# Projecting blocks 0 and 1 in turn per third of the weights in a hybrid RWKV-7 and MLA encoder step on eight cores

## The chip, the cores and the metric

The kernel runs on all eight cores of one Trainium2 chip, one program with different data per core. A core has TensorE (matmuls), VectorE (DVE in the views), ScalarE (ACT), GpSimd (POOL), SyncE (SP, which issues most transfers here) and 16 DMA engines. The time is the device time in microseconds of the slowest core; lower is better. Core `c` owns block `c` of 128 prompt positions and one sample request of 16 tokens. Since the RWKV recurrence is sequential, every core computes the state over a window of 16 meta rows and eight blocks of 128 rows, of which the last is its own (a core with fewer prompt rows before its own has zero rows in front).

## The reference, cut to what matters

One layer: layer norm, one combined projection, RWKV-7 time mixing and latent attention side by side, output projection, MLP. The part that the change touches is the projection with its token shift, and what the time mixing takes from it:

```python
def _project(xn, shift_prev, w_in, mu_shift):
    p = jnp.einsum('bld,dc->blc', xn, w_in)
    pr, pm = p[..., :C_RWKV], p[..., C_RWKV:]
    prev = jnp.concatenate([shift_prev.astype(pr.dtype), pr[:, :-1]], axis=1)
    return pr + mu_shift * (prev - pr), pm, pr[:, -1:]
...
    def step(S, inp):
        r_t, w_t, k_t, v_t, kk_t, a_t = inp
        sa = jnp.einsum('bhij,bhj->bhi', S, -kk_t)
        S = S * w_t[..., None, :] + sa[..., :, None] * (kk_t * a_t)[..., None, :] + v_t[..., :, None] * k_t[..., None, :]
        return S, jnp.einsum('bhij,bhj->bhi', S, r_t)
...
def _mla_latent(pm, kv_norm_g, cos, sin):
    c = _rmsnorm(pm[..., Q_LORA:Q_LORA + KV_LORA], kv_norm_g)
    kr = _rope(pm[..., Q_LORA + KV_LORA:], cos[None], sin[None])
    return c, kr
```

`c` and `kr` (latent rows and rotary keys) of the meta rows, of the own block and of the sample are outputs.

## The kernel before, in words

The program has three phases: `phase_mix(..., late=False)`, the prefix, which projects blocks 0 to 8 and carries the RWKV state through them; `phase_mix(..., late=True)`, the own block's and the sample's outputs; and `phase_mlp`. Block 0 (`u == 0`) holds the 16 meta rows and, from row 32 on, the 16 sample rows. Blocks 1 to 8 have 128 rows each.

The projection is done in single precision by three products of rounded parts. Both the normalised, transposed rows and the weights are split into a rounded high part and the remainder (`hT_hi`, `hT_lo`; `w_hi`, `w_lo`). The 1,440 columns come in three thirds of 480 (`CH`); a step `("project", u, v)` is third `v // 3`, and `v % 3` is high rows by high weights, low rows by high weights, or high rows by low weights, eight matmuls each. I call one such step a part, so a block has nine. ScalarE evacuates a third (`L940`, scaled by `keep`). Each third of the weights is loaded as two halves into `w_raw`; ScalarE makes the high part (a copy, `L940` with output `e_wh`), and VectorE or, for halves 1 and 3, GpSimd the low one (`low_half`, L614).

The order of everything is a hand-written list of steps (`prefix_schedule`, `prefix_iteration`, `late_schedule`). Every engine walks the same list and does its share of each step in that order, so an engine's queue is in list order and a step that waits holds all steps behind it on that engine. The stretches between the semaphore waits are not reordered.

A block's chain in the list: `latent` (ScalarE squares, VectorE norms, GpSimd rotates), `shift` (SyncE copies the previous rows into `prev` by DMA, then `now += mu * (prev - now)`; keys and rates on VectorE at L1213 to L1216, the 512 value columns on GpSimd at L1407 to L1410), `lora`, `key_squares`, `turn_latent`, `turn_lora` (ScalarE tanh at L1000, small transposes on TensorE at L711 and L622), `key_norm`, `lora_up`, `decay` (L729), `keys`, `products`, `turn_b`, `turn_kt`. Then, one iteration later, `grams` (L635), the inversion by Newton steps `newton_t` and `newton_x` (L653 on TensorE, L1292 on VectorE), and the scan over the state. An iteration `i` does the inversion and scan of block `i`, the chain of block `i + 1` (`m`), projects block `i + 2` (`f`) between the Newton steps, and normalises and transposes block `i + 3` (`t`; `ln`, `ln_out` at L1196 and L1197, `turn_h` at L684). Iteration -1 is block 0's chain alone, with block 1's parts ahead of its transposes.

In the last prefix iterations the own columns of the weights (`w_own`) are loaded in four quarters by `load_own` and split by `split_own` (ScalarE, VectorE L1181), for `project_own`. SyncE's share of step `latent` of blocks 0, 8 and 9 stores `c` and `kr` and waits for them first. `begin_masks` (L1150, L1154) fills the identity patterns that the grams need; it may run only when the weights' raw halves, which share its memory, have been read.

## Time and profile before

| | us |
|---|---|
| median of three runs | 855.7 |
| lowest, highest | 854.79, 856.83 |
| the profiled execution, time | 854.14 |
| its span on core 1, the slowest | 852.3 |
| spans of the eight cores | 836.8 to 852.3 |
| mean granted TensorE clock of core 1 | 0.885 |
| TensorE busy, share of the span | 735.9 us, 86% |
| VectorE busy | 489.6 us, 57% |
| ScalarE busy | 286.8 us, 34% |
| GpSimd busy | 154.0 us, 18% |

The page shows busy time by engine, the span in 40 slices, and groups of instructions. Times in the timeline count from the span's start. A timeline row merges like instructions in a row: `x8` is eight of them, and the second number is the time from the start of the first to the end of the last. In brackets stands the engine's idle time before it and what ended it. The granted clock is 1.00 for 2.4 GHz and 0.50 for 1.2 GHz. The prefix phase runs to about 453 us, the late phase to about 655, the MLP to the end.

### The profile page before, as it was taken

To read this page: it belongs to the slowest core of one execution; us is meant where nothing else is said; L and a number is where in the kernel's file an instruction comes from. 1 tells how busy PE (TensorE), PEld (TensorE's weight loads), DVE (VectorE), ACT (ScalarE), POOL (GpSimd) and SP (SyncE) were. 2 spreads that over 40 slices of the span, in tenths; PEclk is the share of its full clock that TensorE was granted. 3 is DMA by queue.
4 is the path that set the end of the run, shared out by engine and by line. 5 is a ranking of instruction groups with operands and counts; after the bars stand their busy time and mean duration, and the time that the engine had idled before them with its cause. 6 is when DMAs were issued, how large, how long until landed. Compare 5 with 4: busy or idle time off the path is not lost. (4 is left out here: it accounts for less than half of the span.)

```text
span 852.3 us, 19241 instructions; the slowest of 8 cores (836.8 to 852.3 us)
## 1 busy us (share of the span) xinstructions
PE 735.9 (86%) x8267; PEld 576.6 (68%) x8267; DVE 489.6 (57%) x906; ACT 286.8 (34%) x540; POOL 154.0 (18%) x148
## 2 busy tenths in 40 slices
PE   5697989999999999997697869897985949999993
PEld 2275777777777777775376547574754839999993
DVE  6666746666667666645632562343252676886556
ACT  4313313324232333233323222232233605765440
POOL 1212302021212120200200160110100003772000
PEclk9896979999999999999798885577879767999997
DMA  8611010000101001311204400300003974988800
GB/s 266 172 35 53 2 49 7 26 31 4 53 3 54 7 26 51 83 48 45 91 2 111 118 2 2 99 1 2 2 1 111 277 221 117 268 271 244 285 3 28
DMA packets 40765, 69.63 MB, mean 82 GB/s; under 512 B 4084, under 2 KB 30772, under 8 KB 40680
## 3 DMA queue, kind: packets, MB, share of 16 engines
q1 hardware_dynamic: 40020, 68.06, 26.9%
q8 instruction: 66, 1.08, 0.5%
q10 hardware_dynamic: 660, 0.34, 0.1%
q14 instruction: 19, 0.16, 0.1%
HBM read 62.03 MB, written 1.25 MB: 74 GB/s over the span
## 5 line engine op out<-in xcount | busy, mean ns | idle before, releaser
L653 PEld LDWEIGHTS e_R<-k_work 64*64 64x64 f32 (+1 forms) x2336 | 74.6, 134 | 33.7 <-issue 18.6
L653 PE MATMUL e_R<-k_work 64*64 64x64 f32 (+1 forms) x2336 | 84.7, 220 | 7.9 <-DVE k_work L1292 7.1
L1642 PE MATMUL c_b<-c_xT,c_w_hi 128*128 128x288 f32 x320 | 84.1, 357 | 2.3 <-DVE c_xT L1768 1.2
L1643 PE MATMUL c_b<-c_xT,c_w_lo 128*128 128x144 f32 x320 | 75.7, 236 | 0.0
L940 ACT ACTIVATE k_work<-e_R 128x512 f32<-128x512 f32 (+4 forms) x74 | 38.0, 538 | 90.4 <-PE e_R L653 83.6
L1642 PEld LDWEIGHTS c_b<-c_xT,c_w_hi 128*128 128x128 f32 x320 | 63.6, 199 | 2.8 <-issue 2.8
L1643 PEld LDWEIGHTS c_b<-c_xT,c_w_lo 128*128 128x128 f32 x320 | 64.7, 202 | 0.0
L662 PE MATMUL e_wide<-e_wh,e_hT_hi 128*128 128x480 f32 (+1 forms) x216 | 58.5, 415 | 7.0 <-ACT e_wh L940 4.7
L1642 PE MATMUL c_b<-c_hid,c_w_hi 128*128 128x288 f32 x256 | 62.6, 340 | 1.7 <-POOL c_hid L1844 1.7
L1844 POOL TENSOR_TENSOR c_hid<-k_work,c_hid 128x144 fp32r<-128x144 f32 x32 | 45.3, 1434 | 91.9 <-ACT c_hid L1732 91.8
L662 PE MATMUL e_wide<-e_wl,e_hT_hi 128*128 128x480 f32 (+1 forms) x216 | 56.5, 405 | 5.1 <-DVE e_wl L614 4.4
L1643 PE MATMUL c_b<-c_hid,c_w_lo 128*128 128x144 f32 x256 | 58.8, 230 | 0.0
L662 PE MATMUL e_wide<-e_wh,e_hT_lo 128*128 128x480 f32 (+1 forms) x216 | 57.5, 411 | 0.0
L1292 DVE SCALAR_TENSOR_TENSOR k_work<-e_R,k_const 128x512 f32<-128x512 f32 (+1 forms) x38 | 24.9, 656 | 50.8 <-PE e_R L653 50.6
L662 PEld LDWEIGHTS e_wide<-e_wh,e_hT_hi 128*128 128x128 f32 (+1 forms) x216 | 39.2, 192 | 17.8 <-issue 5.1
L1642 PEld LDWEIGHTS c_b<-c_hid,c_w_hi 128*128 128x128 f32 x256 | 48.1, 188 | 1.9 <-issue 1.9
L1643 PEld LDWEIGHTS c_b<-c_hid,c_w_lo 128*128 128x128 f32 x256 | 48.9, 191 | 0.0
L662 PEld LDWEIGHTS e_wide<-e_wl,e_hT_hi 128*128 128x128 f32 (+1 forms) x216 | 38.7, 188 | 14.5 <-DVE e_wl L614 4.9
L662 PEld LDWEIGHTS e_wide<-e_wh,e_hT_lo 128*128 128x128 f32 (+1 forms) x216 | 40.2, 194 | 9.6 <-issue 1.6
L1773 DVE TENSOR_TENSOR c_w_lo<-k_work,c_w_hi 128x2048 fp32r<-128x2048 f32 x12 | 27.5, 2293 | 15.0 <-ACT c_w_hi L1724 15.0
L1299 DVE COPY k_work<-e_R 64x256 f32<-64x256 f32 (+1 forms) x30 | 12.6, 421 | 33.9 <-PE e_R L795 33.7
L940 ACT ACTIVATE k_rows<-e_wide,e_keep 128x480 f32<-128x480 f32 (+1 forms) x18 | 11.9, 661 | 59.6 <-PE e_wide L662 59.6
(400 smaller groups left out, 1419.1 us busy)
## 6 DMA issues: line engine op xcount, KB each, us to landing
k_work<-w_up SPq DMA_DIRECT2D x6, 1024.0 KB, 12.6
k_work<-w_down SPq DMA_DIRECT2D x6, 1024.0 KB, 6.5
k_work<-w_all SPq DMA_DIRECT2D x5, 960.0 KB, 13.6
e_own_raw<-w_own SPq DMA_DIRECT2D x4, 1024.0 KB, 9.1
k_front<-w_up SPq DMA_DIRECT2D x3, 1024.0 KB, 6.9
k_rows<-w_up SPq DMA_DIRECT2D x3, 1024.0 KB, 6.7
k_ln<-w_down SPq DMA_DIRECT2D x3, 1024.0 KB, 6.5
k_cT<-w_down SPq DMA_DIRECT2D x3, 1024.0 KB, 6.4
```

The source lines that it names most:

```text
L653: last = pe.matmul(bank[C, CHUNK * h:CHUNK * h + m], lhs[C, h, 0:m], rhs[C, h, 0:m], start=True, stop=True)
L662: last = pe.matmul(bank[0:rows, 0:cols.stop - cols.start], lhs[:, k, 0:rows], rhs[:, k, cols], start=a == 0 and k == 0, stop=a == 2 and k ...
L940: copy = lambda out, in_, **more: act.activation(out, in_, ACT.Copy, **more)
L1292: J.taken(dve.scalar_tensor_tensor(F[0:n, :, 0:m], heads(bank[0:n, :])[:, :, 0:m], -1.0, twice_c[0:n, 0:m].unsqueeze(1).to_broadcast([n, H ...
L1299: last = dve.tensor_copy(by_pair(SA[R, :])[:, g], by_pair(bank[out_rows(n, v, g), :])[:, g])
L1642: pe.matmul(bank[:, 0:2 * MINE], hi, x_.rearrange("p a n -> p (a n)"), start=first, stop=False, skip_group_check=True)
L1643: return pe.matmul(bank[:, 0:MINE], lo, x_[:, 0, :], start=False, stop=last, skip_group_check=True)
L1773: dve.tensor_tensor(shaped(w_lo[q % SPLIT], q), shaped(raw[q % RAW], q), shaped(w_hi[q % SPLIT], q).bitcast(F32), ALU.subtract).then_inc(S ...
L1844: pool.tensor_tensor(hid[:, f, 1, :], act_out[f % 3][:, :], hid[:, f, 0, :].bitcast(F32), ALU.subtract)\
```

## The change

1. Block 1 is normalised and transposed ahead of all weight halves. Then for each third: its two halves are split, then block 0's three parts and block 1's three parts follow.
2. Block 2's norm, transposes and parts 0 to 5 move into iteration -1, between the steps of block 0's chain; parts 6 to 8 stay in iteration 0.
3. `masks` becomes a step of its own behind block 0's `products`.
4. The value shift moves from GpSimd to VectorE, as step `shift_v` behind `key_squares`, in the late phase too.
5. SyncE's latent and rotary key stores move from step `latent` to `turn_lora`.
6. The sample rows' transposed parts are no longer copied for themselves: `hTs` becomes a part of a block 0 buffer `hT0`, and block 0 no longer shares `hT`. Block 2's rows are loaded, and the sample rows stored, ahead of the small constant loads.

```diff
-        return ([(n, m, None) for n in ("latent", "shift")] + [("project", f, v) for v in range(9)]
-                + [(n, m, None) for n in ("lora", "key_squares", "turn_latent", "turn_lora", "key_norm", "lora_up", "decay", "keys",
-                                          "products", "turn_b", "turn_kt")] + [("ln", t, None), ("ln_out", t, None)]
-                + [("turn_h", t, 0), ("turn_h", t, 1)])
+        own, parts = (lambda *names: [(n, m, None) for n in names]), (lambda *vs: [("project", t, v) for v in vs])
+        return (own("latent", "shift") + [("ln", t, None), ("ln_out", t, None), ("turn_h", t, 0), ("turn_h", t, 1)] + parts(0)
+                + own("lora", "key_squares", "shift_v", "turn_latent", "turn_lora") + parts(1) + own("key_norm", "lora_up") + parts(2)
+                + own("decay", "keys") + parts(3, 4) + own("products", "masks", "turn_b", "turn_kt") + parts(5))
...
     def project(v):
-        if 0 <= f <= OWN:
+        if i == 0 and v % 3 == 1:
+            steps.append(("project", f, 6 + v // 3))
+        if i > 0 and f <= OWN:
             steps.append(("project", f, v))
...
-    steps = [("rows", 0, None)] + ln(0) + turn(0) + ln(1) + splits(0, 1, 2) + [("project", 0, v) for v in range(3)]
-    steps += splits(3, 4) + [("project", 0, v) for v in range(3, 6)] + splits(5) + [("project", 0, v) for v in range(6, 9)]
-    steps += turn(1) + ln(2)
+    steps = [("rows", 0, None)] + ln(0) + turn(0) + ln(1) + turn(1)
+    for ch in range(N_CH):
+        steps += splits(2 * ch, 2 * ch + 1) + [("project", u, 3 * ch + part) for u in range(2) for part in range(3)]
...
+                if s == "masks":
+                    dve.wait_ge(S("const_landed"), 16)
+                    begin_masks()
...
+                if s == "shift_v":
+                    d, now = prev[0:n, V_:V_ + W], p_[0:n, V_:V_ + W]
+                    step(dve.tensor_tensor(d, d, now, ALU.subtract))
+                    step(dve.tensor_tensor(d, d, K["mu"][0:n, V_:V_ + W], ALU.mult))
+                    dve.tensor_tensor(now, now, d, ALU.add).then_inc(S("v_shifted"), 1)
...
-                if s == "shift":
-                    wait_prepared(pool, "prev_landed", u, 48)
-                    wait_p(pool, u)
-                    d, now = prev[0:n, V_:V_ + W], p_[0:n, V_:V_ + W]
-                    step(pool.tensor_tensor(d, d, now, ALU.subtract))
-                    step(pool.tensor_tensor(d, d, K["mu"][0:n, V_:V_ + W], ALU.mult))
-                    wait_rows_kept(pool, u)
-                    pool.tensor_tensor(now, now, d, ALU.add).then_inc(S("v_shifted"), 1)
...
+                    sp.wait_ge(S("h_ready"), 1)
+                    sp.dma_start(io["h_sample"], x[0][SMP_ROW:SMP_ROW + DEC_T, :]).then_inc(S("h_s_stored"), 16)
+                    load_x(2)
...
-                if s == "latent" and u in (0, OWN, SMP):
+                if s == "turn_lora" and u in (0, OWN, SMP):
                     wait_prepared(sp, "c_ready", u)
```

ScalarE at the start, behind block 0's transposed rows. `e_wh0` to `e_wh2` are the high parts of the three thirds, `k_rows` and `e_p1` here the projected rows of blocks 0 and 1, and `k_work<-k_rows 16x256` block 0's square for the latent norm. Before:

```order
L940 ACTIVATE e_wh0<-k_work 128x1920 x2
L940 ACTIVATE e_wh1<-k_work 128x1920
L940 ACTIVATE k_rows<-e_wide,e_keep 48x480
L940 ACTIVATE e_wh1<-k_work 128x1920
L940 ACTIVATE e_wh2<-k_work 128x1920
L940 ACTIVATE k_rows<-e_wide,e_keep 48x480
L940 ACTIVATE e_wh2<-k_cT 128x1920
L940 ACTIVATE k_rows<-e_wide,e_keep 48x480
L940 ACTIVATE e_hT_hi<-e_wide 128x512 x2
L986 ACTIVATE k_work<-k_rows 16x256
L940 ACTIVATE e_p1<-e_wide,e_keep 128x480 x3
```

After:

```order
L943 ACTIVATE e_hT_hi<-e_wide 128x512 x2
L943 ACTIVATE e_wh0<-k_work 128x1920 x2
L943 ACTIVATE k_rows<-e_wide,e_keep 48x480
L943 ACTIVATE e_p1<-e_wide,e_keep 128x480
L943 ACTIVATE e_wh1<-k_work 128x1920 x2
L943 ACTIVATE k_rows<-e_wide,e_keep 48x480
L943 ACTIVATE e_p1<-e_wide,e_keep 128x480
L943 ACTIVATE e_wh2<-k_work 128x1920
L943 ACTIVATE e_wh2<-k_cT 128x1920
L943 ACTIVATE k_rows<-e_wide,e_keep 48x480
L943 ACTIVATE e_p1<-e_wide,e_keep 128x480
L988 ACTIVATE k_work<-k_rows 16x256
```

The transposed block 1 (`e_hT_hi 128x512 x2`) now stands ahead of all weight halves. The evacuations of blocks 0 and 1 stand between the thirds, and the last of block 1 ahead of block 0's square.

TensorE behind block 1's last part. `L711`/`L714`, `L622`/`L625` are block 0's small transposes, `L724`/`L727` its lora products, `L729`/`L732` its decay sums, `L684`/`L687` block 2's transposes, `e_wide<-e_wh` and `e_wide<-e_wl` the parts. Before:

```order
L711 MATMUL e_R0<-k_const,k_work 128x16 x2
L712 MATMUL e_R0<-k_const,k_work 32x16
L622 MATMUL e_R1<-k_const,k_work 64x16
L622 MATMUL e_R1<-k_const,k_rows 64x16
L724 MATMUL e_R2<-k_front,k_work 16x512
L724 MATMUL e_R3<-k_front,k_work 16x512
L729 MATMUL e_R0<-k_work,k_const 16x512
L732 MATMUL e_R1<-k_ind,k_work 128x2 x4
L622 MATMUL e_R2<-k_const,k_work 128x16 x4
L622 MATMUL e_R3<-k_const,k_work 128x16 x4
L622 MATMUL e_R0<-k_const,k_work 128x16 x4
L684 MATMUL e_wide<-k_const,k_h 128x128 x8
```

After:

```order
L687 MATMUL e_wide<-k_const,k_h 128x128 x8
L665 MATMUL e_wide<-e_wh0,e_hT_hi 128x480 x8
L714 MATMUL e_R0<-k_const,k_work 128x16 x2
L715 MATMUL e_R0<-k_const,k_work 32x16
L625 MATMUL e_R1<-k_const,k_work 64x16
L625 MATMUL e_R1<-k_const,k_rows 64x16
L665 MATMUL e_wide<-e_wh0,e_hT_lo 128x480 x8
L727 MATMUL e_R2<-k_front,k_work 16x512
L727 MATMUL e_R3<-k_front,k_work 16x512
L665 MATMUL e_wide<-e_wl0,e_hT_hi 128x480 x8
L732 MATMUL e_R0<-k_work,k_const 16x512
L735 MATMUL e_R1<-k_ind,k_work 128x2 x4
```

Block 2's transposes and its part 0 now stand ahead of block 0's small transposes, and further parts between the steps of its chain: one ahead of the lora products, one ahead of the decay sums; behind the last row here follow its parts 3 and 4, ahead of block 0's last transposes.

SyncE at the last block of the prefix. `e_own_raw` are the quarters of the own weights, `o_lat8` the latent store, `k_work<-k_rows` the shift's rows. Before:

```order
L1465 DMA e_own_raw0<-w_own 128x8x256
L1465 DMA e_own_raw1<-w_own 128x8x256
L1550 DMA o_lat8<-k_work 128x256
L1552 DMA o_rope8<-k_work 128x32
L1478 DMA k_work<-k_rows 112x1152
L1478 DMA k_work<-k_rows 15x1152
L1481 DMA k_work<-scratch_carry 1x1152
L1487 DMA o_shift<-k_rows 1x1152
L1465 DMA e_own_raw0<-w_own 128x8x256
L1465 DMA e_own_raw1<-w_own 128x8x256
```

After:

```order
L1466 DMA e_own_raw0<-w_own 128x8x256
L1466 DMA e_own_raw1<-w_own 128x8x256
L1479 DMA k_work<-k_rows 112x1152
L1479 DMA k_work<-k_rows 15x1152
L1482 DMA k_work<-scratch_carry 1x1152
L1488 DMA o_shift<-k_rows 1x1152
L1466 DMA e_own_raw0<-w_own 128x8x256
L1551 DMA o_lat8<-k_work 128x256
L1553 DMA o_rope8<-k_work 128x32
L1466 DMA e_own_raw1<-w_own 128x8x256
```

The shift's copies and the third quarter's load now stand ahead of the latent store.

## Rows read from the trace of the kernel before

**Rows 1.** windows: stretch, us, busy us (x instructions) by engine, PEclk, DMA share, GB/s

```profile
72.00:78.00 6.00, 3.14 (x20) 2.91 (x21) 4.86 (x7) 1.86 (x6) 3.45 (x5) 0.50 0.00 0
...
84.00:90.00 6.00, 6.00 (x49) 4.49 (x49) 4.17 (x4) 0.27 (x1) 3.76 (x3) 0.74 0.11 32
...
166.00:210.00 44.00, 42.69 (x688) 33.72 (x688) 29.46 (x62) 13.78 (x29) 8.26 (x9) 1.00 0.09 27
```

**Rows 2.** timeline, 15 to 30 us: start us, us, engine line operation [idle before]

```profile
15.07 5.19 ACT L940 ACTIVATE e_wh<-k_work 128x1920 fp32r<-128x1920 f32 x3
...
18.65 4.29 POOL L614 TENSOR_TENSOR e_wl<-k_work,e_wh 128x1920 fp32r<-128x1920 f32 x1 [18.20 <-ACT e_wh L940]
...
18.79 5.23 DVE L1196 SCALAR_TENSOR_TENSOR k_x<-k_x,e_mv,k_ln 128x1024 f32<-128x1024 f32 x1
...
25.26 4.22 DVE L614 TENSOR_TENSOR e_wl<-k_work,e_wh 128x1920 fp32r<-128x1920 f32 x2
```

**Rows 3.** timeline, 48 to 66 us, VectorE, SyncE queue and TensorE

```profile
48.55 0.68 DVE L1186 BATCH_NORM_STATS2 e_st<-k_h 128x6 f32<-128x512 f32 x1
...
48.73 2.86 PE L662 MATMUL e_wide<-e_wh,e_hT_hi 128*128 128x480 f32 x8 [1.46 <-DVE e_hT_lo L1207]
...
53.03 1.28 DVE L1197 SCALAR_TENSOR_TENSOR k_h<-k_h,e_sd,k_ln 128x1024 f32<-128x1024 f32 x1
...
56.11 0.34 SPq L1550 DMA_DIRECT2D o_lat<-k_work  x1
...
59.03 1.90 PE L662 MATMUL e_wide<-e_wl,e_hT_hi 128*128 128x480 f32 x8
...
64.23 1.90 PE L662 MATMUL e_wide<-e_wl,e_hT_hi 128*128 128x480 f32 x8
```

**Rows 4.** timeline, 44 to 85 us: masks, block 0's chain, block 2's first part

```profile
44.27 1.79 DVE L1154 COPY k_work<-k_const 64x512 f32<-64x512 f32 x4
...
66.06 0.29 PE L711 MATMUL e_R<-k_const,k_work 16*128 16x16 f32 x2
...
71.71 0.68 DVE L1252 TENSOR_TENSOR k_work<-e_R,k_work 16x512 f32<-16x512 f32 x1 [1.10 <-PE e_R L729]
...
76.87 0.23 DVE L1267 COPY k_work<-e_R 128x64 f32<-128x64 f32 x1
...
77.82 1.97 PE L684 MATMUL e_wide<-k_const,k_h 128*128 128x128 f32 x8
...
79.72 0.83 PE L635 MATMUL e_R<-k_work 64*16 64x16 f32 x48
...
81.24 3.54 PE L662 MATMUL e_wide<-e_wh,e_hT_hi 128*128 128x480 f32 x8 [0.70 <-issue]
```

**Rows 5.** timeline, 86 to 124 us: shift, block 2's last part, block 1's grams

```profile
86.04 0.82 DVE L1213 TENSOR_TENSOR k_work<-k_work,e_p 128x640 f32<-128x640 f32 x1 [0.41 <-DMA k_work<-scratch_carry]
...
86.90 1.79 DVE L1214 TENSOR_TENSOR k_work<-k_work,k_front 128x640 f32<-128x640 f32 x1
...
117.48 3.57 PE L662 MATMUL e_wide<-e_wl,e_hT_hi 128*128 128x480 f32 x8
...
122.45 1.63 PE L635 MATMUL e_R<-k_work 64*64 64x64 f32 x96
```

**Rows 6.** waits of TensorE, 125 to 345 us (us in total, times, longest)

```profile
PE e_R L622 <- ACT k_work L1000: 2.0, 3, 1.1
```

**Rows 7.** timeline, 352 us: a Newton step of TensorE

```profile
352.13 1.15 PE L653 MATMUL e_R<-k_work 64*64 64x64 f32 x32 [1.23 <-DVE k_work L1292]
```

**Rows 8.** timeline, 401 to 412 us: the last block of the prefix

```profile
401.28 1.03 SPq L1465 DMA_DIRECT2D e_own_raw<-w_own  x2
...
403.83 0.60 ACT L940 ACTIVATE k_rows<-e_wide 128x512 f32<-128x512 f32 x1 [1.43 <-PE e_wide L662]
...
409.24 1.91 ACT L940 ACTIVATE e_own_hi<-e_own_raw 128x2048 fp32r<-128x2048 f32 x1 [4.81 <-DMA e_own_raw<-w_own]
...
411.35 0.42 PE L622 MATMUL e_R<-k_const,k_work 128*64 128x128 f32 x1 [5.78 <-ACT k_work L1000]
```

32 lines of the change are left out of this document (14 added, 18 removed).

## The prediction

> **What bounds the kernel now.** The first view to read is the busy time by stretches [rows 1]. From 72 to 78 us TensorE works 3.14 of 6 us and its granted clock is 0.50, the lower of its two levels (1.2 GHz): this is block 0 (the 16 meta rows and the 16 sample rows), whose chain runs alone. From 166 to 210 us TensorE is busy 42.69 of 44 us at 1.00 (2.4 GHz). So ordinary blocks are bound by TensorE's amount of work, and the start is bound by chains of small steps that wait for one another. The change rearranges the start, so the timeline of the start is the second view, read engine by engine, and the waits of the later blocks are the third. I price each stage against the profiled execution (854.14 us), which is 1.6 us under the median of the three runs (855.7); the difference that comes out is then put on the median.
>
> **Stage A, the weights arrive and blocks 0 and 1 are projected.** Now ScalarE starts on the first weight half at 15.07 and takes 1.73 us for each [rows 2]. VectorE's first pass over block 1's rows should take 1.28 us as its like in [rows 3], but takes 5.23, because GpSimd's 4.29 us low half began 0.14 us ahead of it [rows 2]. TensorE's last part of block 1 ends at 66.1 [rows 3]. After the change block 1's transposes stand ahead of the first weight half on ScalarE and TensorE. VectorE has the statistics at 18.8 as now, two passes of 1.28 lead to 21.4 (GpSimd is idle then, so 3.95 us of that stall go), and transposes with their copies take 2.0 [rows 4], so ScalarE is free at about 23.5, 8.4 us later than now. Halves 0 and 1 are rounded at 25.2 and 27.0. The low half on GpSimd (4.29, after VectorE's 2.1 for half 0 has ended at 27.3) lands at 31.6, block 0's third part ends at 32.5, and block 1's three parts at 1.73 each (three in 5.2, the distance of the two rows in [rows 3]) at 37.7.
>
> Now comes what the diff hides: ScalarE is an in-order queue, and the two evacuations of this third stand ahead of the next two halves. Halves 2 and 3 are therefore ready at 40.1 and 41.9, with TensorE idle from 37.7. The same pattern gives 46.6 for GpSimd's next low half, 52.7 for block 1's second third, and 55.1 and 56.9 for the last two halves. VectorE makes both last low halves by 59.3, and the end is about 66.5. So interleaving by thirds wins nothing (+0.4, taken as +0.5). Each pause ahead of a third may also drop the clock. After a wait of 1.46 us the part that starts at 48.73 takes 2.86 instead of 1.90 [rows 3], and one that runs wholly at the lower level takes 3.54 [rows 4]. One such fall costs 1.7 (3.54 - 1.90); I take one, bounds none and three. **Stage A: +2.2** (-1 to +6).
>
> **Stage B, block 0's chain up to its grams.** Now the grams start at 79.72 [rows 4], 13.6 us after the projections ended, because the latent norm, the shift and block 2's layer norm were all done under block 1's projection. After the change three things join the chain. ScalarE evacuates block 1's last third ahead of block 0's square. An evacuation of 512 columns takes 0.60 [rows 8]; with the square of 256 columns, which I estimate at half a microsecond from it, and the hand-over this is 1.3. VectorE then does the latent norm (1.8: from 54.31 to the store at 56.11, which waited for it, [rows 3]), the shift (three operations of 0.82 [rows 5], 2.5), and block 2's norm, 5.8 (48.55 to 54.31, [rows 3]), and TensorE cannot go on before it, since transposes and one part of block 2 are queued ahead of block 0's small transposes. These cost 3.4 (77.82 to 81.24) and 3.5 (cold) [rows 4]. From the small transposes to the decay sums is 5.65 now (66.06 to 71.71, [rows 4]); two more parts are inserted there, 2.6 and 1.8 (clock rising), of which 1.9 fall into waits that exist. That is 8.1. From 71.71 to the copy's end at 77.10 is 5.4 [rows 4], and the masks are now in front of that copy: 1.79 [rows 4] and a fill of the same width, some 0.5. The parts 3 and 4 lie under these (3.5 beside 4.5), block 2's part 5 under the masks. Sum: 1.3 + 1.8 + 2.5 + 5.8 + 3.4 + 3.5 + 8.1 + 5.4 + 2.3 = 34.1, where now 13.6 stand. **Stage B: +20.5** (16 if the clock is up again early, 23 if parts 3 and 4 run at the low level and show).
>
> **Stage C, block 0's inversion with block 1's chain.** Now it takes 42.7 us from 79.72 to 122.45 [rows 4 and 5], with all nine parts of block 2 in it; three are left. What six parts of about 2 us are worth is the question. The chain starts when block 1's shift does, at 86.04, 6.3 us after the grams, set by a transfer behind a block load of 512 KB. After the change the load is long done, and VectorE's own queue (masking copies, latent norm) lets it go 4.3 us after the grams: -2.0. The shift: its second operation takes 1.79 beside GpSimd's value shift, 0.82 alone [rows 5]; two such go, -2.0. Parts 3 and 4 delay the lora steps by 1.2, which goes. Part 8 of 3.57 us stands alone on the path near the end [rows 5]: -3.4. The other parts lie under VectorE's 10 us from decay sums to the last copy, which remains with the norm of block 3 in it. **Stage C: -8.6** (-6 to -17).
>
> **The later blocks.** The value shift (three operations of 512 columns, 2.1 us) moves to VectorE, behind the key squares, where VectorE idles 3.35 us before its next Newton step; its cover in a block is thus sufficient. TensorE's waits for the lora step, 2.0 in three blocks [rows 6], go, and so does one of 1.23 [rows 7], when GpSimd's shift met VectorE's latent norm. **-3.2** (0 to -5). The remaining waits (five of 0.6) belong to the norm and stay.
>
> The Trainium skill, page "GPSIMD Engine Reference", section 8, says that GpSimd shares its memory interfaces with VectorE and that operations with two SBUF inputs contend. The case shows more, a full stop until the other's operation ends (5.23 against 1.28). By contention at half speed the shift would lose about a third less than here, and this term and the shift's share of stage C would be some 1.5 us smaller together.
>
> **The last block.** SyncE's order is the point. Now block 8's latent store stands ahead of its shift and of own-weight load 2, which goes at 401.28 and makes ScalarE wait until 409.24; TensorE waits 5.78 us for the lora step behind it [rows 8]. Afterwards the store is behind both. The load can go when the first own low half is done (about 392), so the data is no longer last: ScalarE's evacuation at 403.83 to 404.43 is. The rounding moves from 409.24 to 404.4. **-4.8** (-2 to -6).
>
> **The late phase.** VectorE gets the three operations of the sample shift, 2.1 us at most, ahead of the reduction of block 8's second head's scores. Either TensorE's scores are later than that anyway (0) or all of it shows (2.1); VectorE has some wait there, so I take **+0.5**.
>
> **Sum:** +2.2 + 20.5 - 8.6 - 3.2 - 4.8 + 0.5 = +6.6, or 860.7 for the profiled execution and **862.3** on the median.
>
> **Rivals.** (1) The start is bound by TensorE's amount, not by chains. For it: TensorE is busy all 6 us from 84 to 90 [rows 1]. Against it: the same stretch's clock is 0.74, and the busy time there is parts filling waits. Then all six parts count, with the clock up: of the nine, some 23.5 us in total, three at 2.0 remain, so stage C gives -17.4. That is 8.8 better, **853.5, faster than before**. It decides once the six parts are on the path for more than 15.2 us.
> (2) The clock falls ahead of every third, and parts 3 and 4 show: 2 x 1.7 + 1.8 = +5.2, **867.5**. For it: a wait of 1.46 us stands ahead of the slow part at 48.73 [rows 3]; against it: each third has over 10 us of dense work behind it.
>
> The Trainium skill's page "TensorE: Matmul & The Clock Gate", section on HAM oscillation, describes a loop in which every burst after a wait begins at the low clock; by that rule this rival would be the likelier of the two, and no row of the present start shows three such bursts.
>
> (3) The last block keeps its wait, because its own-weight load is late for another reason (the queue, or low half 0): +4.8, **867.1**.
> (4) Order without effect: the schedule's order on TensorE and ScalarE does change (the rows of the change show it), so "nothing changes" would need gains to cancel, stage B at +14: **856**.
>
> **Chances.** Forecast 0.48, rival 1 0.22, rival 2 0.16, rival 3 0.07, rival 4 0.07. About 0.2% (1.7 us) is what a measurement of this kernel can tell from no change. Rival 1 lies around that bound, so I give 0.17 of it to faster and 0.05 to same; with rival 4: faster 0.18, same 0.12, slower 0.70. The range 853.5 to 868 takes in the rivals' values.
>
> **What would show it.** Right: the first weight product starts near 25 us; pauses near 38 and 53; the last part of block 1 at 66 to 69; TensorE nearly idle for 11 us after it; block 0's grams at 99 to 103; block 1's grams at 133 to 137; no wait of 5.8 at the last block. Wrong: grams of block 0 before 95 (the norm of block 2 is not in the path), or those of block 1 less than 27 us behind (rival 1).

## The result, and the profile after

The changed kernel is **slower**. Its four executions have a median of 872.4 us (864.1 to 898.7), against 856.3 for the four of before; the ratio of the two is 1.0146, interval 1.0097 to 1.0194. (In the execution of 898.7 one die ran at a lower granted clock than the other; the ratio leaves it out, the median does not.) In a second measurement with more executions the ratio was 1.0113 (1.0085 to 1.0141), with a median of 865.2. Forecast were 862.3 us, a ratio of 1.0077, and a range up to 868.0. So the sign was right and the size too small; the first median lies above the range, the second inside it. The profiled execution alone, 10.0 us over that of before, would be 865.7 on the median of before, inside the range too.

The profiled execution took 864.12 us with a span of 862.3 on core 1, 10.0 more than before. Its head on the page:

```profile
span 862.3 us, 19208 instructions; the slowest of 8 cores (853.1 to 862.3 us)
...
PE 740.9 (86%) x8267; PEld 581.0 (67%) x8267; DVE 480.6 (56%) x934; ACT 286.1 (33%) x538; POOL 103.9 (12%) x118
...
PEclk9986877999999999999797985577869767999997
```

TensorE is busy 740.9 us for 735.9 before, GpSimd 103.9 for 154.0 (the value shift has left it). In the clock's slices (21.6 us each), 3 to 7 read 8, 6, 8, 7, 7; before they read 9, 6, 9, 7, 9 (slices of 21.3 us). The loss lies in the start.

The stages of the prediction, read from the same kind of rows on core 1 of both profiles (each from the start of the row that opens the stage to the start of the one that closes it; the projection's end is the last part's start and its length):

| stage | before, us | after, us | measured | forecast |
|---|---|---|---|---|
| A, to the end of block 1's projection | 66.1 | 69.4 | +3.3 | +2.2 |
| B, to block 0's grams (79.72; 105.14) | 13.6 | 35.7 | +22.1 | +20.5 |
| C, to block 1's grams (122.45; 142.10) | 42.7 | 37.0 | -5.8 | -8.6 |
| D, to block 7's grams (388.25; 403.77) | 265.8 | 261.7 | -4.1 | -3.2 |
| E, to the last block's lora transposes (411.35; 421.96) | 23.1 | 18.2 | -4.9 | -4.8 |
| F, from there to the end | 440.9 | 440.3 | -0.6 | +0.5 |
| sum | | | +10.0 | +6.6 |

Stage D is six blocks: 44.3 us each before, 43.6 after.

**Stage A.** The start's timeline, in the order of time (start us, us, engine, line, operation, idle time before it and what ended it), against [rows 2 and 3]:

```profile
18.56 1.28 DVE L1199 SCALAR_TENSOR_TENSOR k_x<-k_x,e_mv,k_ln 128x1024 f32<-128x1024 f32 x1
...
25.66 3.44 PE L665 MATMUL e_wide<-e_wh,e_hT_hi 128*48 128x480 f32 x8 [2.47 <-ACT e_wh L943]
...
27.28 4.56 POOL L617 TENSOR_TENSOR e_wl<-k_work,e_wh 128x1920 fp32r<-128x1920 f32 x1 [26.84 <-ACT e_wh L943]
...
38.94 0.66 ACT L943 ACTIVATE e_p<-e_wide,e_keep 128x480 f32<-128x480 f32 x1 [4.55 <-PE e_wide L665]
39.49 3.48 ACT L943 ACTIVATE e_wh<-k_work 128x1920 fp32r<-128x1920 f32 x2
...
41.43 3.44 PE L665 MATMUL e_wide<-e_wh,e_hT_hi 128*48 128x480 f32 x8 [2.53 <-ACT e_wh L943]
...
43.06 4.59 POOL L617 TENSOR_TENSOR e_wl<-k_work,e_wh 128x1920 fp32r<-128x1920 f32 x1 [11.21 <-ACT e_wh L943]
...
47.70 1.07 PE L665 MATMUL e_wide<-e_wl,e_hT_hi 128*48 128x480 f32 x4
...
56.51 1.05 PE L665 MATMUL e_wide<-e_wh,e_hT_hi 128*48 128x480 f32 x4 [2.53 <-ACT e_wh L943]
...
59.26 3.22 PE L665 MATMUL e_wide<-e_wh,e_hT_lo 128*48 128x480 f32 x8
...
67.53 1.90 PE L665 MATMUL e_wide<-e_wl,e_hT_hi 128*128 128x480 f32 x8
```

VectorE's first pass over block 1 is back at 1.28 us. The first weight product starts at 25.66 instead of 17. ScalarE rounds the halves of the second third from 39.49, right behind its evacuation at 38.94, though nothing else held them: that is the queue order of the prediction, and TensorE waits 2.53 us for it ahead of the second third and again ahead of the last. Behind each pause parts are slow: 3.44 at 41.43, and 3.22 at 59.26, where dense ones take 1.90. In the second third this costs nothing: the last four matmuls of its third part start at 47.70, when GpSimd's low half has ended (43.06 + 4.59 = 47.65), and block 1's three parts follow without a gap to 54.0.

**Stage B.** From the end of the projection to block 0's grams, against [rows 4]:

```profile
69.47 0.66 ACT L943 ACTIVATE e_p<-e_wide,e_keep 128x480 f32<-128x480 f32 x1 [4.55 <-PE e_wide L665]
...
70.65 0.14 DVE L1161 TENSOR_SCALAR k_work<-k_work 16x1 f32<-16x1 f32 x1 [10.03 <-ACT k_work L988]
...
72.43 0.81 DVE L1217 TENSOR_TENSOR k_work<-k_work,k_rows 16x640 f32<-16x640 f32 x1
...
74.86 0.68 DVE L1189 BATCH_NORM_STATS2 e_st<-k_h 128x6 f32<-128x512 f32 x1
...
80.67 1.97 PE L687 MATMUL e_wide<-k_const,k_h 128*128 128x128 f32 x8 [11.23 <-DVE k_h L1200]
...
84.10 3.54 PE L665 MATMUL e_wide<-e_wh,e_hT_hi 128*128 128x480 f32 x8 [1.46 <-DVE e_hT_lo L1211]
...
88.31 3.57 PE L665 MATMUL e_wide<-e_wh,e_hT_lo 128*128 128x480 f32 x8
...
91.81 2.39 PE L727 MATMUL e_R<-k_front,k_work 65*16 65x512 f32 x4
...
97.21 0.68 DVE L1261 TENSOR_TENSOR k_work<-e_R,k_work 16x512 f32<-16x512 f32 x1 [7.59 <-PE e_R L732]
...
105.14 0.77 PE L638 MATMUL e_R<-k_work 64*16 64x16 f32 x48
```

The reader sees one chain: evacuation, square, latent norm (70.65), shift (72.43), block 2's norm (74.86 to 80.61), transposes (80.67). TensorE waits 11.23 us for it and does nothing at all. Then parts 0 and 1 of block 2 run at 3.54 and 3.57 us, the length of a part at the lower clock (from 84 to 92 us the granted clock is 0.50). Part 1 is that slow on three of the eight cores; on the other five it takes 1.99 to 2.02.

**Stage C.** Busy time by stretch, columns as in [rows 1], block 0's inversion in the kernel after:

```profile
105.10:142.10 37.00, 29.24 (x288) 21.36 (x288) 21.99 (x56) 9.29 (x23) 2.51 (x5) 0.68 0.04 11
```

and in the kernel before:

```profile
79.70:122.40 42.70, 39.16 (x337) 29.58 (x336) 24.19 (x56) 10.63 (x25) 7.66 (x7) 0.79 0.09 27
```

TensorE has 9.9 us less to do (39.16 to 29.24) but the stage is only 5.8 shorter, and the granted clock fell from 0.79 to 0.68. The same operations of block 1's chain, after:

```profile
114.10:123.40 9.30, 9.30 (x34) 5.15 (x31) 3.07 (x12) 1.40 (x3) 0.62 (x1) 0.50 0.00 0
...
114.11 3.78 PE L727 MATMUL e_R<-k_front,k_work 65*128 65x512 f32 x4
...
118.36 3.57 PE L665 MATMUL e_wide<-e_wh,e_hT_lo 128*128 128x480 f32 x8
...
121.72 1.91 PE L732 MATMUL e_R<-k_work,k_const 128*128 128x512 f32 x2
...
130.18 2.82 PE L625 MATMUL e_R<-k_const,k_work 128*128 128x128 f32 x12 [4.18 <-DVE k_work L1271]
...
133.16 0.68 DVE L1276 COPY k_work<-e_R 128x512 f32<-128x512 f32 x1
```

and before:

```profile
94.80:101.00 6.20, 6.20 (x44) 4.19 (x41) 4.21 (x14) 1.35 (x3) 0.62 (x1) 1.00 0.00 0
...
94.85 1.98 PE L724 MATMUL e_R<-k_front,k_work 65*128 65x512 f32 x4
...
97.25 1.99 PE L662 MATMUL e_wide<-e_wh,e_hT_lo 128*128 128x480 f32 x8
...
99.08 1.02 PE L729 MATMUL e_R<-k_work,k_const 128*128 128x512 f32 x2
...
106.65 1.69 PE L622 MATMUL e_R<-k_const,k_work 128*128 128x128 f32 x12 [0.46 <-DVE k_work L1262]
...
109.63 0.68 DVE L1267 COPY k_work<-e_R 128x512 f32<-128x512 f32 x1
```

The lora products took 1.98 and take 3.78, the part behind them 1.99 and 3.57, the decay sums 1.02 and 1.91. TensorE is busy without a gap in both windows, at a granted clock of 1.00 before and 0.50 after. The lora products take 1.98 on all eight cores before and 3.78 on all eight after. The transposes of keys and products took 1.69 and take 2.82, but this is hidden: they end at 133.0, and VectorE, busy with block 3's norm until 133.2, copies them only then.

**Stages D and E.** TensorE's waits between 145 and 361 us (us in total, times, longest), against [rows 6]: the wait for the lora step is gone. Those that are left, for the Newton step and the scan, are the same as before to the tenth.

```profile
PE e_R L656 <- DVE k_work L1301: 3.1, 5, 0.6
PE e_R L808 <- DVE k_work L1308: 2.2, 5, 0.5
```

The last block, against [rows 8]: the load of the third quarter goes at 407.22, six microseconds ahead of the latent store, and ScalarE's rounding at 419.86 follows its evacuation without a wait. TensorE's wait for the lora step is 0.85 instead of 5.78.

```profile
407.22 0.40 SPq L1466 DMA_DIRECT2D e_own_raw<-w_own  x1
...
413.17 0.37 SPq L1551 DMA_DIRECT2D o_lat<-k_work  x1
...
419.86 1.90 ACT L943 ACTIVATE e_own_hi<-e_own_raw 128x2048 fp32r<-128x2048 f32 x1
...
421.96 0.30 PE L625 MATMUL e_R<-k_const,k_work 128*64 128x128 f32 x1 [0.85 <-ACT k_work L1002]
```

### The profile page after: what moved, and what is told of

Its sections match the earlier page's. It is cut to its first block and busy times, and to the rows that moved or that the text cites. A ratio compares the mean times of both kernels' runs of the same rounds, so it can differ in the third digit from the quotient of the medians.

```text
span 862.3 us, 19208 instructions; the slowest of 8 cores (853.1 to 862.3 us)
## 1 busy us (share of the span) xinstructions
PE 740.9 (86%) x8267; PEld 581.0 (67%) x8267; DVE 480.6 (56%) x934; ACT 286.1 (33%) x538; POOL 103.9 (12%) x118
## 5 line engine op out<-in xcount | busy, mean ns | idle before, releaser
L656 PEld LDWEIGHTS e_R<-k_work 64*64 64x64 f32 (+1 forms) x2336 | 75.3, 135 | 34.4 <-issue 21.3
L665 PEld LDWEIGHTS e_wide<-e_wh,e_hT_hi 128*128 128x128 f32 (+1 forms) x216 | 38.7, 190 | 21.3 <-issue 10.5
L1301 DVE SCALAR_TENSOR_TENSOR k_work<-e_R,k_const 128x512 f32<-128x512 f32 (+1 forms) x38 | 25.0, 657 | 44.0 <-PE e_R L656 43.7
L1414 POOL TENSOR_SCALAR k_work<-k_work 128x512 f32<-128x512 f32 (+1 forms) x10 | 6.2, 616 | 232.7 <-ACT k_work L1018 232.7
```

What stands on the lines that cost most here:

```text
L656: last = pe.matmul(bank[C, CHUNK * h:CHUNK * h + m], lhs[C, h, 0:m], rhs[C, h, 0:m], start=True, stop=True)
L665: last = pe.matmul(bank[0:rows, 0:cols.stop - cols.start], lhs[:, k, 0:rows], rhs[:, k, cols], start=a == 0 and k == 0, stop=a == 2 and k ...
L1301: J.taken(dve.scalar_tensor_tensor(F[0:n, :, 0:m], heads(bank[0:n, :])[:, :, 0:m], -1.0, twice_c[0:n, 0:m].unsqueeze(1).to_broadcast([n, H ...
L1414: pool.tensor_scalar(a[0:n, :], a[0:n, :], 0.5, 0.5, ALU.mult, ALU.add).then_inc(S("a_ready"), 1)
```

## The experiments

Theory 1 is the prediction's: the loss is the start's, because block 0's latent norm and shift and block 2's norm have lost block 1's nine parts as cover; the two small edits gain. Its rivals blame the low clock of the parts between the chain's steps, or take the gains for a consequence of block 2's parts being done early.

The cores of one execution differ by up to 19 us, so the table gives for each profile the mean over its eight cores of three starts: block 0's grams, block 1's grams, the last block's lora transposes. The ratio to before is that of the timed executions.

| kernel | block 0 | block 1 | last block | ratio (interval) |
|---|---|---|---|---|
| before | 80.4 | 121.5 | 409.4 | 1 |
| before, second profile | 80.4 | 121.2 | 409.7 | 1.0015 (0.9985 to 1.0044) |
| changed | 102.7 | 139.3 | 419.2 | 1.0146 (1.0097 to 1.0194) |
| changed, again | 104.1 | 139.2 | 419.2 | 1.0113 (1.0085 to 1.0141) |
| schedule undone | 79.0 | 119.9 | 400.2 | 0.9904 (0.9868 to 0.9941) |
| schedule undone, again | 79.1 | 120.5 | 400.8 | 0.9905 (0.9874 to 0.9937) |
| thirds alone | 97.1 | 138.9 | 418.8 | 1.0105 (1.0069 to 1.0141) |
| block 2's parts alone | 86.1 | 122.2 | 402.4 | 0.9928 (0.9903 to 0.9954) |
| last third covers the norms | 100.1 | 135.0 | 414.9 | 1.0130 (1.0078 to 1.0181) |
| next halves ahead | 94.4 | 129.6 | 409.7 | 1.0033 (1.0003 to 1.0063) |
| stores later alone | 79.3 | 120.7 | 406.1 | 0.9935 (0.9901 to 0.9969) |
| values on VectorE alone | 79.0 | 120.1 | 405.0 | 0.9892 (0.9852 to 0.9933) |
| late values on GpSimd | 78.4 | 119.6 | 399.6 | 0.9893 (0.9846 to 0.9940) |
| undone, low halves on VectorE | 77.1 | 117.4 | 397.6 | 0.9923 (0.9896 to 0.9951) |
| the same, all halves first | 82.7 | 122.7 | 403.0 | 0.9929 (0.9896 to 0.9963) |
| the same, masks behind norm | 70.4 | 110.6 | 391.0 | 0.9716 (0.9668 to 0.9764) |
| the same, transposes early | 69.7 | 109.0 | 389.5 | 0.9746 (0.9701 to 0.9790) |

**The changed kernel again.** No edit.

> The changed kernel once more, beside the three others of this call, for its ratio in more rounds. The profiled execution was 10.0 us over that of before (864.12 against 854.14), while the median of its other executions was further off. If the change costs what the profile shows, the ratio is near 1.012. If it also makes executions with one pair of cores at a lower granted clock more frequent, it is 1.015 or more and its executions scatter more than those of before.

Measured 1.0113: the scatter of the first measurement was not the change's own. The change costs what the profile shows.

**Schedule undone**, which keeps only the value shift on VectorE, the later stores, and item 6 of the change (block 0's own buffer, and the load of block 2's rows ahead of the small constants):

```diff
-    steps = [("rows", 0, None)] + ln(0) + turn(0) + ln(1) + turn(1)
-    for ch in range(N_CH):
-        steps += splits(2 * ch, 2 * ch + 1) + [("project", u, 3 * ch + part) for u in range(2) for part in range(3)]
+    steps = [("rows", 0, None)] + ln(0) + turn(0) + ln(1) + splits(0, 1, 2) + [("project", 0, v) for v in range(3)]
+    steps += splits(3, 4) + [("project", 0, v) for v in range(3, 6)] + splits(5) + [("masks", 0, None)]
+    steps += [("project", 0, v) for v in range(6, 9)] + turn(1) + ln(2)
...
-        if i == 0 and v % 3 == 1:
-            steps.append(("project", f, 6 + v // 3))
-        if i > 0 and f <= OWN:
+        if 0 <= f <= OWN:
             steps.append(("project", f, v))
```

> The changed kernel with the order of the start, of iteration -1 and of block 2's parts put back as before; kept are the value shift on VectorE and the later stores (and the load of block 2's rows ahead of the constants). Theory 1 (the loss is the start's: block 0's chain has lost block 1's parts as cover): block 0's grams are back at 79 to 80 us, and the gains seen behind block 1's grams stay (3 to 4 us over the later blocks, 4.9 in the last, 0.6 late): 8 to 10 us faster than before, ratio 0.989 to 0.991. Theory 2 (the gains behind block 1's grams come from block 2's parts being done early, which keeps later queues ahead): most of the 4 us of the later blocks goes, and it is 5 to 6 us faster than before, ratio 0.993 to 0.994.

Measured 0.9904 and the last block 9.2 us ahead of before, as theory 1 has it; the rival's 0.993 to 0.994 is at the interval's edge. The grams of ordinary blocks come 43.7 us apart here too, for 44.3 before, so this gain does not hang on block 2's parts.

**Thirds alone**: the changed kernel with iteration -1 as

```diff
+        return (own("latent", "shift", "lora", "key_squares", "shift_v", "turn_latent", "turn_lora", "key_norm", "lora_up",
+                    "decay", "keys", "products", "masks", "turn_b", "turn_kt")
+                + [("ln", t, None), ("ln_out", t, None), ("turn_h", t, 0), ("turn_h", t, 1)])
```

> The changed kernel with block 2's norm, transposes and parts back where they were before; blocks 0 and 1 stay in turn per third, and the masks stay behind the products. Theory 1: projections end near 69.4, then block 0's square, latent norm and shift (5.7 us) are exposed, then its chain as before (11.0) with the masks (2.3), then block 2's norm and transposes (7.8), which stand ahead of block 0's grams: grams of block 0 at about 96, so 16 us behind the kernel with the schedule undone, and 6 to 7 over before, ratio 1.007 to 1.009. Theory 2 (the loss is in block 2's parts between the chain's steps, run at the low clock): grams of block 0 below 86, 3 to 6 us behind the kernel with the schedule undone, ratio 0.993 to 0.997.

Block 0's grams came at 97.1 (96 expected, the rival said below 86); the ratio of 1.0105 is a little above the 1.007 to 1.009 expected. In its timeline TensorE waits 7.42 us for block 2's norm ahead of the transposes:

```profile
95.01 1.97 PE L685 MATMUL e_wide<-k_const,k_h 128*128 128x128 f32 x8 [7.42 <-DVE k_h L1198]
```

Of the 19.0 us by which the changed kernel is behind the one with the schedule undone at the last block, this order, with the masks behind the products, makes 18.6 (418.8 - 400.2).

**Block 2's parts alone**: the changed kernel with the old start and block 1's nine parts in front of block 2's transposes and parts 0 to 5.

```diff
-        return (own("latent", "shift") + [("ln", t, None), ("ln_out", t, None), ("turn_h", t, 0), ("turn_h", t, 1)] + parts(0)
+        return (own("latent", "shift") + [("project", f, v) for v in range(9)] + [("turn_h", t, 0), ("turn_h", t, 1)] + parts(0)
```

> The changed kernel with the start as before (block 0's nine parts, then block 1's nine with block 0's latent norm, shift and block 2's norm beside them), but block 2's transposes and parts 0 to 5 between the steps of block 0's chain. Theory 1: block 2's norm is hidden, so grams of block 0 come at about 85 (66.1 + 3.4 for the transposes + 1.9 for part 0 + 8.1 + 5.4), 5 us later than with the schedule undone, and block 0's inversion is shorter by about 4: ratio 0.990 to 0.993, within 1 to 2 us of the kernel with the schedule undone. Theory 2 (the parts cost their low-clock time here and bring nothing in the inversion): grams of block 0 at 89 or later, 5 us or more behind the kernel with the schedule undone, ratio 0.996 or more.

Grams at 86.1, 7.1 us later than with the schedule undone, and 2.2 at the last block (402.4 - 400.2). Theory 1's 85 was nearer than the rival's 89, but the low clock has its share: on three of the eight cores part 1 takes 3.57 us, on the other five 2.00 to 2.02, with lora products of 1.89 behind it. The slowest core is one of the three:

```profile
72.53 3.57 PE L665 MATMUL e_wide<-e_wh,e_hT_lo 128*128 128x480 f32 x8
```

**Last third covers the norms**:

```diff
     for ch in range(N_CH):
-        steps += splits(2 * ch, 2 * ch + 1) + [("project", u, 3 * ch + part) for u in range(2) for part in range(3)]
+        steps += splits(2 * ch, 2 * ch + 1) + [("project", 0, 3 * ch + part) for part in range(3)]
+        if ch == N_CH - 1:
+            steps += [("latent", 0, None), ("shift", 0, None)] + ln(2)
+        steps += [("project", 1, 3 * ch + part) for part in range(3)]
```

> The changed kernel with one move: block 0's latent norm and shift and block 2's norm stand ahead of block 1's last three parts instead of behind them, so that the 5.2 us of these parts cover them. Theory 1 (each microsecond of these steps is on the path behind the projections): block 0's grams come 5 to 6 us earlier than in the changed kernel (105.1), at 99 to 100, and the ratio falls from 1.011 to about 1.005. Rival (VectorE is not what TensorE waits for there, but the low clock and the parts' places): grams stay within 1.5 us, ratio 1.010 or more.

In the traces block 0's grams came 2.6 to 4.0 us earlier than in the two profiles of the changed kernel, and the last block 4.3, so these steps are on the path. It is less than the 5 to 6 expected, and the timed ratio, 1.0130 with an interval of 0.010, can't show it.

**Next halves ahead**: the splits of the next third, high and low halves, in front of block 1's last part.

```diff
+    steps += splits(0, 1)
     for ch in range(N_CH):
-        steps += splits(2 * ch, 2 * ch + 1) + [("project", u, 3 * ch + part) for u in range(2) for part in range(3)]
+        steps += [("project", 0, 3 * ch + part) for part in range(3)] + [("project", 1, 3 * ch), ("project", 1, 3 * ch + 1)]
+        if ch < N_CH - 1:
+            steps += splits(2 * ch + 2, 2 * ch + 3)
+        steps += [("project", 1, 3 * ch + 2)]
```

> The changed kernel with another single move: the rounding of the next third's two halves stands ahead of block 1's last part of the third on ScalarE, so that it no longer waits behind that part's evacuation. Theory 1 (the pauses of 2.5 us ahead of thirds 2 and 3, and the low clock behind them, come from ScalarE's order): both pauses go, the first product of third 2 starts at about 38.8 instead of 41.4, and block 1's last part ends near 62 instead of 69.4; ratio about 1.003. Rival (the halves or GpSimd's low halves are late anyway): the pauses move to the third product of block 0 in each third and at most 2 us are gained, ratio 1.009 or more.

```profile
38.47 1.90 PE L669 MATMUL e_wide<-e_wh,e_hT_hi 128*48 128x480 f32 x8
...
57.53 1.90 PE L669 MATMUL e_wide<-e_wl,e_hT_hi 128*128 128x480 f32 x8
```

The pauses are gone: the second third starts at 38.47 without a wait, every part behind it takes 1.9, and the last ends at 59.4 instead of 69.4. One place in the list was worth 10.0 us of projection: 5.1 of pauses, and 4.4 because the six parts of a third take 10.6 us here, where those of the two later thirds took 12.5 and 12.9. These 4.4 are not the clock's alone. In the second third the parts also had to wait for GpSimd's low half, which starts at 37.62 here and not at 43.06; in the last one a wait of 0.56 for a high half lay among them. Of the 10.0, 9.5 are left at the last block (419.2 - 409.7).

**Stores later alone** and **values on VectorE alone**, each on the kernel before:

```diff
-                if s == "latent" and u in (0, OWN, SMP):
+                if s == "turn_lora" and u in (0, OWN, SMP):
```

> The kernel before with one edit: SyncE stores the latent rows and rotary keys at step turn_lora instead of latent. My stage of the last block: the third quarter's load no longer stands behind a store that waits for the latent norm, so ScalarE's wait of 4.8 us for it goes and everything behind comes 4 to 5 us earlier: ratio 0.994 to 0.995. Rival (the data is late for another reason, or VectorE's norm holds the chain anyway): ratio 0.999 or more.

Measured 0.9935; the last block is 3.3 us ahead. ScalarE's rounding no longer waits, where it waited 4.81 (here core 1):

```profile
404.85 1.90 ACT L940 ACTIVATE e_own_hi<-e_own_raw 128x2048 fp32r<-128x2048 f32 x1
```

```diff
-    at("lora", "key_squares", "turn_latent", "turn_lora")
+    at("lora", "key_squares", "shift_v", "turn_latent", "turn_lora")
...
+                if s == "shift_v":
+                    d, now = prev[0:n, V_:V_ + W], p_[0:n, V_:V_ + W]
+                    step(dve.tensor_tensor(d, d, now, ALU.subtract))
+                    step(dve.tensor_tensor(d, d, K["mu"][0:n, V_:V_ + W], ALU.mult))
+                    dve.tensor_tensor(now, now, d, ALU.add).then_inc(S("v_shifted"), 1)
...
-                if s == "shift":
-                    wait_prepared(pool, "prev_landed", u, 48)
```

> The kernel before with one edit: the value shift on VectorE as step shift_v behind key_squares. My term for the later blocks: 0.6 us per block less from block 1 on (43.7 instead of 44.3 between the grams), and block 0's inversion shorter by 1 to 2 us, so 4 to 6 us earlier at the last block and about 0.5 later in the late phase: ratio 0.994 to 0.996. Rival (2.1 us more on VectorE in each block delay its Newton steps as much as they spare): grams 44.3 us apart as before, ratio 0.999 or more. With the stores' gain the two should give the 0.990 of the kernel with the schedule undone.

The grams of ordinary blocks come 43.7 us apart, the last block is 4.4 us ahead and the ratio 0.9892. At the last block the two nearly add up (3.3 + 4.4 against 9.2 for both together with item 6). In the time they do not visibly: 0.9935 times 0.9892 would be 0.983, and both together measure 0.9904. The intervals are about as wide as this difference. The 0.9892 is also more than the 0.994 to 0.996 expected and more than 4.4 us explain; the cause is open.

**Low halves on VectorE**, on the kernel with the schedule undone:

```diff
-ON_POOL = (1, 3)
+ON_POOL = ()
```

> The kernel with the schedule undone (ratio 0.990), with low halves 1 and 3 on VectorE instead of GpSimd. Theory (an operation of two inputs on GpSimd keeps VectorE's from running until it ends, so that GpSimd's 4.3 us are lost to VectorE where it would need 2.1 itself): VectorE's first pass over block 1 takes 1.3 instead of 5.2, the third product of block 0 starts near 23.6 instead of 27.5, and all that follows comes 3 to 4 us earlier; ratio about 0.986. Rival (the engines only happen to collide there, or other waits take the place): within 1 us of the kernel with the schedule undone, ratio 0.989 or more.

```profile
18.75 1.28 DVE L1196 SCALAR_TENSOR_TENSOR k_x<-k_x,e_mv,k_ln 128x1024 f32<-128x1024 f32 x1
```

VectorE's pass takes 1.28 instead of 5.23, as expected, but only 1.9 of the 4 us arrive at block 0's grams, and the timed ratio, 0.9923, is no better than the 0.9904 without this edit (0.986 was expected). The next rows tell why. VectorE reaches the masks earlier and waits for the last constants there, and block 1's low part stands behind them:

```profile
41.69 0.48 DVE L1149 MEMSET k_work<- 128x512 f32 x1 [3.50 <-DMA k_ind<-ind]
...
45.42 2.51 PE L662 MATMUL e_wide<-e_wh,e_hT_hi 128*128 128x480 f32 x8 [3.36 <-DVE e_hT_lo L1208]
```

The constants are this late through item 6 of the change, which this kernel keeps. SyncE issues them behind the load of block 2's rows, and that load waits 13.4 us for the store of the sample rows to land. The last constant is issued at 18.95 in the kernel before (first row) and at 33.45 here:

```profile
18.95 2.28 SPq L1512 DMA_DIRECT2D k_ind<-ind  x1
...
33.45 0.73 SPq L1510 DMA_DIRECT2D k_ind<-ind  x1
```

No run moved the load of block 2's rows back by itself.

**All halves first**, with the low halves still on VectorE:

```diff
+    steps = [("rows", 0, None)] + ln(0) + turn(0) + ln(1) + splits(0, 1, 2, 3, 4, 5) + [("masks", 0, None)]
+    steps += [("project", 0, v) for v in range(6)] + turn(1) + [("project", 0, v) for v in range(6, 9)] + ln(2)
```

> The same with all six halves rounded ahead of the first evacuation, and block 1 transposed between block 0's second and last third; the rest of the order as in the kernel with the schedule undone. Theory (the start is bound by ScalarE's order and by VectorE's queue, not by the weights' arrival): all high halves are ready near 25.5, all low ones near 35, block 0's last part ends near 41 instead of 45.7, block 1's last near 57 instead of 66; ratio 0.978 to 0.982. Rival (weights arrive later than the order asks, or the clock stays low): block 1's last part ends after 61, ratio 0.985 or more.

This missed. The high halves were ready by 28.6, 3 us later than expected, since ScalarE waited three times for the weights themselves (0.65 to 1.10 us), and the low ones by 33.8. But then VectorE stood 8.72 us ahead of the masks, for the same constants as above, and TensorE 12.50 behind it (core 2):

```profile
42.52 0.48 DVE L1148 MEMSET k_work<- 128x512 f32 x1 [8.72 <-DMA k_ind<-ind]
...
45.81 3.40 PE L661 MATMUL e_wide<-e_wh,e_hT_hi 128*48 128x480 f32 x8 [12.50 <-DVE e_hT_lo L1207]
```

**Masks behind the norm**, which takes the wait for the constants out of the way:

```diff
+    steps = [("rows", 0, None)] + ln(0) + turn(0) + ln(1) + splits(0, 1, 2, 3, 4, 5)
+    steps += [("project", 0, v) for v in range(6)] + turn(1) + [("project", 0, v) for v in range(6, 9)] + ln(2) + [("masks", 0, None)]
...
                             dve.wait_ge(S(f"w_lo{j}"), 1)
-                        wait_weights(dve)
...
                     begin_masks()
+                    wait_weights(dve)
```

> The kernel with all six halves rounded first lost 12.5 us on TensorE from 33.3 to 45.8 because VectorE's masks, which wait for the last constants (landed at 42.5), stood ahead of block 1's low part. Here the masks and that wait stand behind block 2's norm. Theory (the start is bound by the order in these queues): VectorE finishes block 1's low part near 35, block 0's last part ends near 41, block 1's last near 57 and block 0's grams start near 70 instead of 79.9: 10 us faster than the kernel with the schedule undone, ratio 0.977 to 0.981. Rival (block 2's norm, the masks, the latent norm and the shift no longer fit beside block 1's parts, or the clock stays low): grams at 75 or later, ratio 0.985 or more.

```profile
34.79 2.68 PE L661 MATMUL e_wide<-e_wh,e_hT_hi 128*48 128x480 f32 x8 [1.68 <-DVE e_hT_lo L1207]
...
55.45 1.90 PE L661 MATMUL e_wide<-e_wl,e_hT_hi 128*128 128x480 f32 x8
```

Block 1's last part ends at 57.4 on the slowest core, and block 0's grams come at 70.4 on the mean. The ratio is **0.9716** (0.9668 to 0.9764), more than the 0.977 expected, a median of 836.9 us: 2.8% faster than the kernel before, and the best measured.

**Transposes early**:

```diff
-                      "products", "turn_b", "turn_kt") + [("ln", t, None), ("ln_out", t, None), ("turn_h", t, 0), ("turn_h", t, 1)])
+                + [("turn_h", t, 0), ("turn_h", t, 1)] + own("products", "turn_b", "turn_kt"))
```

> The same with block 2's transposes ahead of block 0's products instead of behind its last transposes, where TensorE waits 2.8 us for VectorE. Theory (work of 2.0 us that fits a wait is free): block 0's grams come 1 to 2 us earlier than in the kernel above, with the ratio 0.002 lower. Rival (its two 0.7 us copies on VectorE and two on ScalarE stand in front of the chain's own and cost as much): within 0.5 us of it, or later.

The grams came 0.7 us earlier in the mean and the timed ratio is 0.9746 (0.9701 to 0.9790). The gain is undecided, and small at best.

**The late phase.** On the mean of the cores, from its first matmul to the MLP's first, it took 199.3 us in the first profile of before and 202.6 in that of the changed kernel, which would be +3.3 for a term of +0.5. Three more runs asked whether that is the change's.

> The kernel before once more, for a second profile of it. In its first profile the late phase (from its first matmul to the MLP's first) took 199.3 us on the mean of the eight cores, in those of all changed kernels 202.0 to 203.7. Theory F1 (the value shift on VectorE costs the late phase 3 us): it takes 199 to 200 again. Theory F2 (one profile of before was short there, the late phase differs from execution to execution): 201 us or more, and my term of +0.5 for the late phase stands.

> The kernel with the schedule undone, with the sample's value shift in the late phase back on GpSimd as in the kernel before. F1: the late phase takes 199 to 200 us on the mean of the cores and the kernel is about 3 us faster than the one with the schedule undone in the same call. F2: 202 to 204 us as there, and the two agree within 1 us.

> The kernel with the schedule undone again, as the comparison of this call: ratio 0.990 as before (0.9868 to 0.9941), late phase 203 to 204 us by either theory.

The second profile of before has 203.5, the kernel with the late shift on GpSimd 203.4, the one with it on VectorE 203.3. So the first profile of before was the short one; the late value shift costs nothing that shows.

## Why the prediction was right in sign and too small

**Stage A** (+2.2 forecast, +3.3 measured). ScalarE's queue order was the right reading, with the halves at 41.2 and 43.0 for 40.1 and 41.9. The failed step is the clock: "I take one" fall, at 1.7 us. Without a fall the forecast had the thirds end at 37.7, 52.7 and 66.5; they ended at 38.9, 54.0 and 69.4, so they were 1.2, 0.1 and 1.6 us longer. The last is the fall that was taken. The first third, for which nothing was taken, began with parts of 3.44 and 3.07 us. The second had its fall too, and hid it behind GpSimd's low half. So rival 2's first half came about in the rows but only in part in the time; its second half is out, since from the decay sums to the grams, where parts 3 and 4 lie, it took 7.9 us for 7.7. What was not weighed at all is how much the same reading offers: putting the next halves ahead of one evacuation gains 10 us.

**Stage B** (+20.5, +22.1). The sum's terms, forecast and measured: evacuation, square and hand-over 1.3 and 1.2; latent norm 1.8 and 1.8; shift 2.5 and 2.4; block 2's norm 5.8 and 5.8; transposes with copies 3.4 and 3.4; part 0 3.5 and 3.5; small transposes to the decay sums 8.1 and 9.7; from there to the grams 7.7 and 7.9. The one term that was mis-sized is "2.6 and 1.8 (clock rising)" for two parts: on this core the clock had not risen, part 1 took 3.57, and the lora products behind it 2.39 where they had taken 1.89.

**Stage C** (-8.6, -5.8) is the largest miss, just outside its own bounds of -6 to -17. In five steps, before and after: grams to the shift's start 6.3 and 3.3 us; from there to the lora products 8.8 and 5.7; from these to the addition behind the decay sums 5.4 and 9.6; from there to the last copy 9.4 and 9.4; from the copy to block 1's grams 12.8 and 8.9. The gains that were forecast came, and were larger: -10.0 for -8.6. The step "the other parts lie under VectorE's 10 us" holds for its place (9.4 and 9.4). What failed is a term that was put at nothing: between the lora products and the decay sums the chain is TensorE's own, and there it ran at half the clock, +1.8 for the lora products, +1.6 for the part between, +0.9 for the decay sums, 4.3 in all. The granted clock of the whole stage is 0.79 with the six parts and 0.68 without them. That the thinner work lowers it is the likely cause; no run kept the work and changed the clock alone. Rival 1, that all six parts count, is out: it wanted grams of block 1 at less than 27 us, and they came at 37.0.

**Stage D and E** (-8.0, -9.0). Right, each step on its row: the wait of [rows 6] is gone, that of 5.78 is 0.85. The two single edits confirm them (4.4 and 3.3 us at the last block). **Stage F** could not be told from nothing, as above.

**The whole.** Three stages missed to the same side because TensorE's parts and products were priced at the upper clock where they ran at the lower: 1.1, 1.6 and 2.8 us, 5.5 together. Stages D to F gave 2.1 more than forecast, which leaves the 3.4 between +10.0 and +6.6. The mean over the eight cores weighs the misses otherwise. There stages A and B together are +22.3 and +23.7 in the two profiles, for 22.7 forecast, and stage C is -4.5 and about -6 for -8.6. So stage C is the miss of all cores, and those of A and B are in good part the profiled core's.

These steps carry the forecast of 862.3 to 865.7, which its range holds. They do not explain the first median of 872.4: what it has beyond that stands in executions other than the profiled one (870.6, 874.2 and 898.7), the second measurement did not repeat it (863.3 to 868.9), and its cause stays open. That second measurement (1.0113 of 855.7, or 865.4) lies between the forecast and rival 2's 867.5.

The Trainium skill, page "TensorE: Matmul & The Clock Gate", section on HAM oscillation, describes bursts that each begin at the low clock behind a wait; I gave it 0.16 as rival 2. The rows of the changed kernel show slow parts in all three thirds (3.44 at 25.66, 3.44 at 41.43, 3.22 at 59.26), but the first four matmuls of the last third still took 1.05, and the granted clock from 25.6 to 32 us reads 1.00, so the first third's fall is read from the lengths alone. The prediction said that no row of the present start shows three such bursts. The trace of the kernel before did show them: besides the 2.86 at 48.73, these two stand behind a wait:

```profile
17.02 3.43 PE L662 MATMUL e_wide<-e_wh,e_hT_hi 128*48 128x480 f32 x8 [2.32 <-ACT e_wh L940]
...
27.46 3.44 PE L662 MATMUL e_wide<-e_wl,e_hT_hi 128*48 128x480 f32 x8 [4.40 <-DVE e_wl L614]
```

The Trainium skill's page "GPSIMD Engine Reference", section 8, says that GpSimd and VectorE contend in operations with two SBUF inputs; this case's trace agrees, and shows it as a full stop (5.23 us against 1.28 with the low halves on VectorE).

## What to carry to other kernels

Before work is interleaved to fill a start, list what the old order hid under it: here a layer norm, a latent norm and a shift, 10 us of VectorE that 17.4 us of another block's matmuls covered. In a hand-written order the place of an evacuation or of a wait for constants in one engine's queue can be worth as much as the order of the matmuls: two such places moved the start by 10 and 12 us here. A load that is moved forward and then waits holds up what is issued behind it, as block 2's rows held the constants. And when work is taken out of a stretch with waits, price what stays at the lower clock, and count it only where no slower engine works beside it.

## What was not expected of the hardware

GpSimd's low half of two inputs (4.3 us) held VectorE's pass of 1.28 us for 5.23, while VectorE does the same half in 2.16 itself: giving GpSimd a share of such work brought block 0's grams 1.9 us later, though the timed ratio does not show it. A pause of TensorE can cost more than its length: 5.1 us of pauses ahead of two thirds went together with 4.4 us more for the parts behind them, and both vanished with one move in the list. Not all of the 4.4 is the slower clock's: in the second third GpSimd's low half would have held the parts as long. And six parts taken out of a stretch left the chain's own products there at half the clock, on every core: 1.98 us became 3.78.
